# Banded attention: key heads laid out in blocks of 128 rows, zeros in the other head's 64

## The edit

The key region of stage A gets two blocks in place of one, each of 128 rows. Block g holds key head g in the rows that it had before and zeros in the other 64. The zeros are written by VectorE in each layer, and the turned keys are copied out one head at a time. The score matmuls of stage A take all 128 rows of the queries (both heads) and of block g. The region of stage A and B1 grows to 10752 columns, and the buffer becomes one flat row; the scratch for dynamic DMA is set to 1024 at build.

```diff
@@ -50,6 +50,7 @@
 WINDOW_A = 128
 DILATION_PAIRS = ((128, 1), (512, 4), (2048, 16))
 REGION = 9216
+REGION_A = 10752
 GROUP = {"A": 4, "B0": 4, "B1": 4, "X": 2}
 STAGES = ("A", "B0", "B1", "X")
 
@@ -417,7 +418,7 @@
         W_IN = sb("w_landed_tile", [P, 2, TILE])
         W_HI = sb("w_hi", [P, 2, TILE], F32R)
         W_LO = sb("w_lo", [P, 2, TILE], F32R)
-        R = sb("regions", [P, 2, REGION], F32R)
+        R = sb("regions", [P, REGION_A + REGION], F32R)
         SCR = sb("scratch", [P, 3 * TILE])
         G = sb("gain", [P, D])
         PR = sb("probs", [P, PR_SLOTS, 512])
@@ -492,7 +493,7 @@
         xt = [XT[:, s, :].rearrange("p (k n) -> p k n", k=KD) for s in range(2)]
 
         memt_keys = [XT[:, s, 0:KD * MTOK].rearrange("p (k n) -> p k n", k=KD) for s in range(2)]
-        memt = [R[:, 0, s * KD * MTOK:(s + 1) * KD * MTOK].rearrange("p (k n) -> p k n", k=KD) for s in range(2)]
+        memt = [R[:, s * KD * MTOK:(s + 1) * KD * MTOK].rearrange("p (k n) -> p k n", k=KD) for s in range(2)]
 
         def region(stage, what):
 
@@ -504,17 +505,18 @@
                 else:
                     at, rows, cols = (0, HX, MTOK) if what == "k" else (2 * HX * MTOK, NM, HX * HDX)
             else:
-                dq, dk, dv = (4, 1, 128) if stage == "A" else (2, 2, 256)
+                dq, dk, dv = (4, 2, 128) if stage == "A" else (2, 2, 256)
                 at, rows, cols = {"q": (0, dq, TOK), "k": (2 * dq * TOK, dk, TOK),
                                   "v": (2 * (dq + dk) * TOK, NT, dv)}[what]
             size = rows * cols
             if what == "v":
                 hd = HDX if stage == "X" else HD
-                return R[:, n, at:at + 2 * size].rearrange("p (r h s c) -> p r h s c", r=rows, s=2, c=hd)
-            return [R[:, n, at + s * size:at + (s + 1) * size].rearrange("p (r c) -> p r c", r=rows)
+                return R[:, n * REGION_A + at:n * REGION_A + at + 2 * size].rearrange("p (r h s c) -> p r h s c", r=rows, s=2, c=hd)
+            at += n * REGION_A
+            return [R[:, at + s * size:at + (s + 1) * size].rearrange("p (r c) -> p r c", r=rows)
                     for s in range(2)]
 
-        hid = [R[:, :, :].rearrange("p a b -> p (a b)")[:, s * 8 * TOK:(s + 1) * 8 * TOK] for s in range(2)]
+        hid = [R[:, s * 8 * TOK:(s + 1) * 8 * TOK] for s in range(2)]
 
         def scr(n):
             return SCR[:, n * TILE:(n + 1) * TILE]
@@ -572,12 +574,17 @@
             stage, c, p = it[2:]
             tok = slice(2 * p * P, 2 * (p + 1) * P)
             if stage == "A" and c == 2:
-                return [region(stage, "k")[s][:, 0, tok] for s in range(2)], bank[:, 0:256]
+                return None
             if stage == "A":
                 dst = [region(stage, "q")[s][:, 2 * c:2 * c + 2, tok] for s in range(2)]
             else:
                 dst = [region(stage, "qk"[c])[s][:, 0:2, tok] for s in range(2)]
             return dst, bank.rearrange("p (d n) -> p d n", d=2)
+
+        def key_half(it, g):
+
+            tok, rows = slice(2 * it[4] * P, 2 * (it[4] + 1) * P), slice(HD * g, HD * g + HD)
+            return ([region("A", "k")[s][rows, g, tok] for s in range(2)], PS[rows, t_bank(it), 0:256])
 
         def t_src(it):
 
@@ -838,7 +845,7 @@
                         pe.wait_ge(lo_done, at(l, ("t", "qk", stage, 1, 2)))
                     q, k = region(stage, "q"), region(stage, "k")
                     if stage == "A":
-                        rows, qd, kd = slice(HD * (h // 4), HD * (h // 4) + HD), h % 4, 0
+                        rows, qd, kd = slice(0, P), h % 4, h // 4
                     elif stage == "X":
                         rows, qd, kd = slice(0, P), h, h
                     else:
@@ -990,6 +997,12 @@
                     own(l, nc.scalar.activation(junk, src, ACT.Square, accum_out=ST[:, col:col + 1]))
                 elif kind == "rstd":
                     pass
+                elif kind == "t" and it[1:4] == ("qk", "A", 2):
+                    act.wait_ge(turned, at(l, it))
+                    for g in range(2):
+                        (hi, _), src = key_half(it, g)
+                        ins = nc.scalar.copy(hi, src)
+                    ins.then_inc(hi_done, 1)
                 elif kind == "t":
                     act.wait_ge(turned, at(l, it))
                     (hi, _), src = t_dst(it)
@@ -1143,6 +1156,10 @@
                     rstd(l, first, n, 512 if what in ("oa", "ob") else D, it[2:] or range(4))
                 elif kind == "sinks":
 
+                    for s in range(2):
+                        for g in range(2):
+                            rows = slice(HD - HD * g, P - HD * g)
+                            nc.vector.memset(region("A", "k")[s][rows, g, :].bitcast(F32), 0.0)
                     dve.wait_ge(const_landed, 16 * 5)
                     own(l, nc.vector.tensor_scalar(SINK[:, :], SINKS[:, bass.ds(l * HA, HA)], -1.0, None, ALU.mult))
                 elif kind == "scale":
@@ -1162,6 +1179,12 @@
                         src, dst = X[:, t, :], scr(t % 2)
                     ins = nc.vector.scalar_tensor_tensor(dst, src, RS[:, col:col + 1], G[:, c], ALU.mult, ALU.mult)
                     ins.then_inc(scaled, 1)
+                elif kind == "t" and it[1:4] == ("qk", "A", 2):
+                    dve.wait_ge(hi_done, at(l, it))
+                    for g in range(2):
+                        (hi, lo), src = key_half(it, g)
+                        ins = nc.vector.tensor_tensor(lo, src, hi.bitcast(F32), ALU.subtract)
+                    ins.then_inc(lo_done, 1)
                 elif kind == "t":
                     dve.wait_ge(hi_done, at(l, it))
                     (hi, lo), src = t_dst(it)
@@ -1446,7 +1469,7 @@
     from concourse.bass_utils import run_bass_kernel_spmd
 
     arrays = {n: np.ascontiguousarray(a) for n, a in lay_out({n: np.asarray(a) for n, a in inputs.items()}).items()}
-    nc = build(lambda: bacc.Bacc("TRN2", target_bir_lowering=False, num_devices=1), arrays)
+    nc = build(lambda: bacc.Bacc("TRN2", target_bir_lowering=False, num_devices=1, dynamic_dma_scratch_size=1024), arrays)
     r = run_bass_kernel_spmd(nc, [{n + "_dram": a for n, a in arrays.items()}], core_ids=[0])
     y = r.results[0]["out"]
     return y[None, 0:SEQ], y[None, SEQ:TOK]
```

## The computation

```python
qa = apply_rope(qa.reshape(n, S, N_HEADS_A, HEAD_DIM), cos, sin)     # 8 heads of 64
ka = apply_rope(ka.reshape(n, S, N_KV_A, HEAD_DIM), cos, sin)        # 2 heads of 64
va = va.reshape(n, S, N_KV_A, HEAD_DIM)
oa, _ = banded_attention(qa, ka, va, WINDOW_A, S, sink)
...
s = jnp.einsum('nqkgd,nskd->nkgqs', qi, ki).astype(jnp.float32) * scale
s = jnp.where(mask, s, NEG)
m = jnp.maximum(jnp.max(s, axis=-1), sk)
p = jnp.exp(s - m[..., None])
den = jnp.sum(p, axis=-1) + jnp.exp(sk - m)
o = jnp.einsum('nkgqs,nskd->nqkgd', p, vi.astype(jnp.float32)) / den
```

## Baseline

| what | before |
|---|---|
| median of three runs | 2472.69 us (2468.74 to 2481.58) |
| the profiled execution: span | 2470.9 us |
| TensorE matmuls busy, of the span | 2326.3 us (94%) |
| VectorE, ScalarE, GpSimd busy | 1008.7, 618.6, 755.3 us |
| chain that ended last, by engine | PE 85%, DVE 7%, issue 3%, ACT 3%, DMA 1% |
| banded stage of layer 1, layer 2 | begins near 105 us, near 1330 us |
| from 105 to 240 us, TensorE waited for VectorE at L1238 / L1168 regions / L1168 probs_turned | 2.9 / 0.9 / 0.4 us |
| VectorE idle ahead of the first rotation (L1189), layer 1, layer 2 | 13.59 us, 13.28 us |
| TensorE idle ahead of the value matmuls at 155.24 us | 1.36 us, for L1238 |
| granted clock, 155 to 165, 165 to 175, 175 to 185 us | 0.63, 0.50, 0.84 |
| memsets of keys | none |

### One profiled run, no edit

One profiled execution on the slowest core, in us unless ns is written; L12 is line 12 of the kernel. 1 busy time (PEld: TensorE's weight loads), 2 busy tenths in 40 slices (PEclk: granted clock), 3 DMA queues, 4 the chain that ended last, 5 costly groups with the idle time before them and its releaser, 6 DMA issues.

```text
span 2470.9 us, 38738 instructions
## 1 busy us (share of the span) xinstructions
PE 2326.3 (94%) x13580; PEld 2020.6 (82%) x13580; DVE 1008.7 (41%) x2066; ACT 618.6 (25%) x1469; POOL 755.3 (31%) x436
## 2 busy tenths in 40 slices
PE   5999999899899999999979999989898999999996
PEld 5988987788688888888879889778876888888885
DVE  4467465454422222212255755553454331231233
ACT  3245345124311001100133543442242110110011
POOL 2211202341233443443422112023412443444432
PEclk9989979999899999999989999799997999999998
DMA  5100011421112112112131001123201112112121
GB/s 215 49 18 27 27 52 44 137 77 35 35 60 64 64 59 68 59 61 66 60 131 50 18 27 35 52 94 103 69 20 51 59 60 68 59 63 64 60 68 69
DMA packets 42725, 154.36 MB, mean 62 GB/s; under 512 B 4832, under 2 KB 5088, under 8 KB 42336
## 3 DMA queue, kind: packets, MB, share of 16 engines
q1 hardware_dynamic: 32688, 117.40, 14.6%
q10 hardware_dynamic: 9904, 35.22, 4.1%
HBM read 143.16 MB, written 9.44 MB: 62 GB/s over the span
## 4 chain that ended last, share of the span: by engine, by line
PE 85%; DVE 7%; issue 3%; ACT 3%; DMA 1%; ACTq 0%; DVEq 0%; SPq 0%
PE ps L699 78%; PE ps L736 7%; DMA scratch<-mem_in_dram 1%; DVE x_turned L1168 1%; DVE scratch L1163 1%; ACT x_turned L996 1%; DVE probs_turned L1168 0%; DVE newton L1129 0%; DVE x_residual L1163 0%; ACT probs_turned L996 0%; DVE regions L1256 0%; ACT scratch L955 0%; DVE rstd L1130 0%; DVE scratch L1301 0%; DVE scratch L1292 0%
## 5 line engine op out<-in xcount | busy, mean ns | idle before, releaser
L660 POOL CAST w_hi<-w_landed_tile 128x1024 fp32r<-128x1024 f32 x216 | 227.3, 1052 | 1666.5 <-PE ps L699 1650.1
L699 PE MATMUL ps<-x_turned,w_hi 128*128 128x512 f32 (+1 forms) x3200 | 714.8, 344 | 9.7 <-issue 5.0
L699 PEld LDWEIGHTS ps<-x_turned,w_hi 128*128 128x128 f32 x3200 | 549.9, 190 | 118.8 <-issue 10.8
L699 PE MATMUL ps<-w_hi,x_turned 128*128 128x256 f32 (+1 forms) x2304 | 548.9, 322 | 6.5 <-ACT scratch L1028 5.3
L662 POOL TENSOR_TENSOR w_lo<-w_landed_tile,w_hi 128x1024 fp32r<-128x1024 f32 x216 | 527.8, 2444 | 17.3
L699 PEld LDWEIGHTS ps<-w_hi,x_turned 128*128 128x128 f32 x2304 | 399.7, 195 | 31.7 <-ACT scratch L1028 5.7
L699 PE MATMUL ps<-x_turned,w_lo 128*128 128x512 f32 x1600 | 422.3, 342 | 0.0
L699 PE MATMUL ps<-w_hi,regions 128*128 128x512 f32 (+1 forms) x1312 | 380.1, 371 | 2.2 <-DVE scratch L1304 2.1
L699 PE MATMUL ps<-w_lo,x_turned 128*128 128x256 f32 (+1 forms) x1152 | 363.0, 315 | 0.0
L699 PEld LDWEIGHTS ps<-w_hi,regions 128*128 128x128 f32 x1312 | 240.7, 190 | 46.6 <-DVE scratch L1304 4.7
L1077 ACT ACTIVATE scratch<-scratch 128x768 f32<-128x768 f32 x44 | 37.2, 846 | 883.6 <-DVE scratch L1301 883.6
(11 more groups left out here) (73 smaller groups left out, 1978.4 us busy)
## 6 DMA issues: line engine op xcount, KB each, us to landing
w_landed_tile<-weights_dram SPq DMA_DIRECT2D x216, 512.0 KB, 3.3
scratch<-mem_in_dram ACTq DMA_DIRECT2D x24, 512.0 KB, 4.9
gain<-gains_dram ACTq DMA_DIRECT2D x13, 512.0 KB, 3.8
x_hbm<-x_residual ACTq DMA_DIRECT2D x2, 3072.0 KB, 15.4
x_residual<-x_hbm ACTq DMA_DIRECT2D x4, 1536.0 KB, 7.8
x_residual<-x_in_dram SPq DMA_DIRECT2D x6, 512.0 KB, 7.7
out<-scratch ACTq DMA_DIRECT2D x6, 512.0 KB, 2.6
mask_b<-masks_dram SPq DMA_DIRECT2D x1, 448.0 KB, 10.4
```

The source lines that it names most:

```text
L660: nc.gpsimd.tensor_copy(W_HI[:, s, :], W_IN[:, s, :]).then_inc(w_rounded, 1)
L699: ins = pe.matmul(dst, lhsT, rhs, start=start, stop=stop, skip_group_check=True)
```

## Forecast, written ahead of the run

The prediction took TensorE to bound the banded stage: -11.5 us for half-height units plus 1.6 us for key readouts, near -10, of which 8 us were kept after VectorE waits, giving 2464.5 us, range 2453 to 2474.

## Measured

The kernel now needs 1.0% less time.

The changed kernel took 2454.33 us (median of 12 runs, 2448.09 to 2466.34); the kernel before, run beside it, took 2476.15 us (12 runs, 2468.74 to 2490.85). The ratio is 0.990, interval 0.9878 to 0.9923: about 1% faster. That is inside the range of the prediction, but the gain is 21.8 us between the medians, where 8 were forecast. One run of a kernel described further on, the changed kernel with its 64-row slices put back, took 2510.49 us at a mean clock of 0.940, over 1.5% above that kernel's fastest run, and is left out of its median, ratio and means.

A forecast was written before the change was run, and what follows sets the result against it.

The forecast's parts named there:

- TensorE bounds the banded stage: Banded stage: TensorE sets the time, busy in nearly all of it, its few waits being for VectorE.
- A unit loses 0.12 us to its half height: Banded score units: 0.12 us lost behind each where the array changes height; 96 units, 11.5 us gained.
- Added work: Banded stage: four memsets per layer hide in VectorE's idle time; the first split key readout adds 1.6 us in all.
- Some 2 us come back as waits for VectorE: Banded stage: TensorE gets sooner to its waits for VectorE, so of near 10 us gained 8 are kept.
- The clock may move the time either way: Layer 1, 165 to 175 us: a lower-clock stretch costs some 12 us; shorter units may remove it or bring another.
- The feared opposite: Both layers: longer VectorE waits lower the clock, two more stretches, 24 us, end at 2488 us; slower by over 0.5%: 0.08.

## Looking back

### Why the gain was nearly three times the predicted one

The main cause: a 64-row operand among 128-row ones keeps TensorE from loading the next weights ahead, at both edges of every banded score unit, and the change removes both edges of 96 units. With the 64-row slices alone put back in the changed kernel, and the padded layout kept, it took 2488.25 us against 2477.79 of the kernel before: the whole gain was gone. With one 64-row matmul of three it took 2487.02 us, and with the first and third (four changes of height in a unit) 2539.20. TensorE's work goes by the changes of height and by what stands next to them, not by the number of matmuls that have it: two changes cost 0.25 us around a unit between value matmuls and transposes, and 0.39 us among matmuls over 256 columns. About half of the gain (26.2 us between the mean spans on one chip) is this work, about half a higher granted clock that goes with the height of the operands.

The prediction, point by point:

- TensorE bounds the banded stage, with short waits for VectorE. Right: 3.3 us of such waits stood in a stage of 115.07 us before.
- A unit loses 0.12 us to its half height, once, behind it, so 11.5 us in all. That it stands at a change of height, and once per unit whatever its width, was right. That it stands behind the unit alone was wrong, and so the size: this is the first step that failed. The cost was read from the start of the score to the start of the next work, and that leaves the edge ahead of the unit, and the transposes behind it, out. The value matmuls ahead take 0.36 us now and took 0.46, the transposes behind 0.14 and 0.19. A unit saves 0.25 us between values and transposes, 0.39 between projection matmuls: at least 96 x 0.25 = 24 us of TensorE's work.
- Added work: memsets free, the first key readout 0.8 us later per layer. Right: the wait of the first score went from 0.92 to 1.73 us, and VectorE still idled 9.50 us behind the memsets.
- Some 2 us come back as waits for VectorE. Mis-sized too: TensorE's waits inside a layer's stage went from 3.3 to 6.6 us, so 6.6 us come back in the two layers. At full clock 48 x 0.25 = 12 us of TensorE's work were saved per layer and the stage got 8.1 us shorter. With the measured terms the sum is -24 + 1.6 + 6.6 = -15.8 us, where the prediction had -8.
- The clock may move the time either way (some 12 us for the stretch in layer 1, where the windows give 10.2), and stood outside the sum. This is the step that failed most. On one chip the mean span was 2478.8 us before and 2452.6 after, 26.2 less; the mean granted clock was 0.9529 and 0.9585, so the time lost to it was 116.9 and 101.8 us. By this account, of the 26.2 us 15.1 are clock and 11.1 are the rest. It counts the clock somewhat too high: the stage at full clock, 8.1 us shorter in each of two layers, less 1.6 us of readouts, gives 14.6 us of work and leaves 11.6 for the clock. So clock and work gave 11 to 15 us each, the work above the predicted 8; two errors in it (a unit saved twice as much, VectorE took back more) partly met. The clock part is not the luck of single runs: twelve further runs of the change had 0.952 to 0.963 (mean 0.958), nineteen of the kernel before 0.947 to 0.957, and putting the 64 rows back into the changed kernel gave a mean of 0.951.

So the part that is work was undersized by some 3 to 7 us, and about half of the measured gain is clock that the sum left out. That the clock part follows the height of the operands is shown by undoing it; that it does not come from the zeros is shown too, as real values in their place gave 2451.93 us at a mean clock of 0.958. How the height acts on the clock stays open. In the profiled executions the clock took 10.2 us from the two banded stages before, 13.6 with the 64 rows put back, and 1.7 to 3.4 in three executions with 128 rows; the rest of the kernel lost 98 to 109 us in each, in no order by height. In layer 1 of one pair the clock fell behind the same pause for VectorE, and came back within 5 us after and in some 20 us before; but the same pause left the clock at 1.00 in layer 2 of the kernel before, and in layer 1 of another execution of the change, so the pause alone does not decide. With one 64-row matmul per unit the mean clock was 0.955, between the two, at the same number of changes, and its runs (0.952 to 0.958) overlap both sides: whether the missed loads, the rows or only the shifted timing count could not be told apart. The feared opposite, longer waits that pull the clock down in both layers, did not come: the waits in the stage did double, and the mean clock rose.

### What to carry to other kernels

Where units with fewer than 128 contraction rows stand among full ones, read TensorE's timeline from the last full matmul ahead of the unit to the second one behind it; the cost sits at both edges, and the unit's own length shows only part of it. Padding the contraction to 128 rows with zeros costs no columns, and paid here, where the zeros could be written in idle time. Check what share of the gain comes back as waits for the next engine (here VectorE: of 12 us saved per layer the stage kept 8.1), and give the granted clock a term of its own, by its mean over many runs.

### What the runs showed of the hardware that was not expected

- Two changes between 64 and 128 rows cost 0.39 us inside a unit of three matmuls over 256 columns, more than the unit itself (three times 0.12 us), and 0.25 us when they stand between short value matmuls and transposes. At the edges weight loads started with their matmul, elsewhere 0.12 us ahead.
- The mean granted clock of a whole run moved with the height of the operands in 288 of its 13580 matmuls: 0.9529 to 0.9585, worth 11 to 15 us.
- The same pause of TensorE, 1.36 us, was followed by some 20 us at the lower clock in layer 1 of the kernel before and by none in layer 2.
- Real values instead of zeros in half the rows of the streamed operand changed neither the time (ratios 0.989 and 0.9885) nor the clock (0.9577 and 0.9585).
